# Two transformer blocks on one core: warm products ahead of the head, the second attention's two ends, one gate merged from PSUM, three weight units split by VectorE, and a last tile in column halves

### Which function is being tuned?

```
u = rms_norm(h, norm_mix)
z_pool, q, k, v, g_pool, g_attn = split(u @ w_in)          # 512, 512, 128, 128, 1024, 1024 columns
y_pool = multiscale_pool(z_pool, w_group, pool_scale) @ w_pool_branch   # pooled differences, 4 products of 128x128, a scale
y_attn = windowed_gqa(q, k, v, sink) @ w_attn_branch       # 8 query heads of 64, blocks of 128 tokens, band of 3 blocks
merged = sigmoid(g_pool) * y_pool + sigmoid(g_attn) * y_attn
h = h + merged @ w_out
u = rms_norm(h, norm_ffn)
h = h + (silu(u @ w_ffn_gate) * (u @ w_ffn_up)) @ w_ffn_down
return rms_norm(h, norm_final)
```

### What was edited?

It has six parts. The diff below is cut.

1. **Head.** PE multiplies tiles whose result nobody reads into a PSUM bank: 16 products of 128x128 at the start (on a tile that DVE sets to zero), 8 behind the transposes of tile 0, 6 behind those of tile 1.
2. **Three units.** The low part of the second unit of ffn, q2 and ffn2 is made by DVE behind its last `ht_lo` of the stage, no longer by POOL.
3. **Start of the second attention.** The maxima come out negated in one instruction, in all 16 pairs; the wait for the pool units moves to the first pooling step.
4. **End of the second attention.** The 3 gate pieces that were left stand ahead of the last pair's transposes; 2 pieces of `group` between its two turns; DVE instead of ACT copies the last pair's turned probabilities; ACT makes the high part of the first poolb unit one pair earlier, and the scaled first half `yp_hi` ahead of the last attention copy; `poolb` goes first through the half of the input that comes first.
5. **Last gate.** In the last of the four uses DVE multiplies into PSUM and adds from PSUM into `merged`, in both blocks.
6. **Tail.** The last tile's product is ended by column halves, and DVE's add and ACT's sum of squares go by halves; the second root takes the first half's sum as its bias. DVE's order for the other tiles is add, final, add, final. SP issues the outputs as they come, the last one in two halves, the second of them by ACT.

```diff
+        ALONE_LO = [UNIT0[name] + 1 for name in ("ffn", "q2", "ffn2")]
...
+            for tt in range(NT):
+                sp.wait_ge(y_ready, tt + 1)
+                cc = slice(0, D if tt < NT - 1 else 512)
+                sp.dma_start(xt_out[tt][:, cc], Y[:, tt, cc]).then_inc(out_done, 16)
+            sp.wait_ge(out_done, 16 * (NT + 1))
...
             for n in range(N_UNITS):
-                if DVE_LO0 <= n < DVE_LO1:
+                if DVE_LO0 <= n < DVE_LO1 or n in ALONE_LO:
                     continue
...
                 if k == 0:
                     transposes(k, 1)
+                    idle_products(6, ident)
...
-                    fill(4 if i == 0 else 0 if i == len(pairs2) - 1 else 3)
+                    fill(4 if i == 0 else 3)
                     for h in range(2):
                         pe.wait_ge(a2["probs"], 2 * i + h + 1)
                         if h:
-                            fill(1 if i == len(pairs2) - 1 else 2)
+                            if i + 1 < len(pairs2):
+                                fill(2)
+                            else:
+                                fill_group(2)
                             pe.wait_ge(a2["turned_taken"], 2 * i + 1)
...
-                    fill(2 if i == len(pairs2) - 1 else 3)
+                    if i + 1 < len(pairs2):
+                        fill(3)
...
+                if behind is None:
+                    tt, tok = NT - 1, slice((NT - 1) * P, NT * P)
+                    for c, full in enumerate((half_done, row_full)):
+                        for g in (groups - 2, groups - 1):
+                            for kk in range(2):
+                                wh, wl = rows_of(n0 + g, 2, kk, c * 512, 512)
+                                last = mm3(bank(2 * tt + c), HIh[:, g % RING, kk, tok], HIl[:, 2 * g + kk, tok], wh, wl,
+                                           False, g == groups - 1 and kk == 1)
+                        last.then_inc(full, 1)
...
+            def idle_products(n, tile):
+
+                for i in range(n):
+                    mm(ps[:, 6, 0:P], tile, tile, start=True, stop=True)
+
+            pe.wait_ge(rb_ready, 2)
+            idle_products(16, Y[:, 3, 0:P])
             pe.wait_ge(ident_in, 16)
             transposes(0, 0)
+            idle_products(8, ident)
             first_unit("qk", 0)
...
+            def pooled_unit():
+                n, d = UNIT0["poolb"], USE0["poolb"]
...
+                for use in range(2):
+                    wait_pair(d + use)
+                    for part in range(2):
+                        made = USE0["group"] + part
+                        pe.wait_ge(pair_taken[made % 2], made // 2 + 1)
+                        for c in range(2):
+                            cc = use * 256 + c * P
+                            for k in (2 * part, 2 * part + 1):
+                                last = mm3(bank(2 * ((d + use) % 2) + c), wh[:, k, cc:cc + P], wl[:, k, cc:cc + P],
+                                           YPh[:, k, :], YPl[:, k, :], k == 0, k == 3)
+                    last.then_inc(pair_full, 1)
...
-                for h in range(2):
+                for h in range(2 if i + 1 < len(pairs2) else 0):
                     act.wait_ge(a2["turned"], 2 * i + h + 1)
...
+                if i + 1 == len(pairs2):
+                    pooled_hi(0)
                 act.wait_ge(a2["out"], i + 1)
                 actf(it["out"], bank(7, P), ACT.Copy).then_inc(a2["out_taken"], 1)
-                if i % 2 == 0:
-                    hi(UNIT0["gatep"] + i // 2 + 2)
+                if i % 2 == 0 and i + 2 < len(pairs2) or i == len(pairs2) - 3:
+                    hi(UNIT0["gatep"] + (i + 1) // 2 + 2)
+            pooled_hi(1)
...
+            tt = NT - 1
+            for half in range(2):
+                act.wait_ge(x_ready, NT * 3 + (tt + 1, tt + 3)[half])
+                cc = slice(half * 512, half * 512 + 512)
+                ins = actf(Y[:, tt, cc], Xr[:, tt, cc], ACT.Square, accum_out=stat[:, 51 + 11 * half:52 + 11 * half])
...
+            actf(stat[:, 55:56], stat[:, 62:63], ACT.Sqrt, scale=1.0 / D, bias=stat[:, 63:64]).then_inc(rms_ready, 1)
+            act.wait_ge(y_ready, NT + 1)
+            act.dma_start(out.rearrange("(t p) d -> t p d", p=P)[tt][:, 512:], Y[:, tt, 512:]).then_inc(out_done, 16)
...
+            def alone_lo(n):
+                dve.wait_ge(hi_ready, n + 2)
+                v.tensor_tensor(Wl[:, n % RING, :], raw[:, n % RING, :], f32(Wh[:, n % RING, :]), ALU.subtract).then_inc(lo_dve, 1)
...
+                    elif u == uses - 1:
+                        order(v.tensor_tensor(src, G[:, 2 * u:2 * u + 2, :], src, ALU.mult))
+                        v.tensor_tensor(m, src, m, ALU.add).then_inc(merge_ready, 1)
+                        dve.wait_ge(merge_ready, uses * (k + 1))
+                        dve.sem_inc(pair_taken[d % 2], 1)
+                        merge_lo(k, u - 1, M)
...
-                order(v.reduce_max(stat[:, st:st + 2], LG[:, :, 0:n + 1], AX.X))
-                v.tensor_scalar(stat[:, st + 2:st + 4], stat[:, st:st + 2], -1.0, None, ALU.mult).then_inc(a2["maxima"], 1)
+                v.reduce_max(stat[:, st + 2:st + 4], LG[:, :, 0:n + 1], AX.X, negate=True).then_inc(a2["maxima"], 1)
...
+            dve.wait_ge(a2["out"], len(pairs2) - 1)
+            for h in range(2):
+                dve.wait_ge(a2["turned"], 2 * len(pairs2) - 1 + h)
+                v.tensor_copy(PT2[h][:, 0:2, :].rearrange("p a b -> p (a b)"), bank(6, 2 * P)).then_inc(a2["turned_taken"], 1)
...
+            tt = NT - 1
+            for half in range(2):
+                dve.wait_ge(*((half_done, 5), (row_full, NT * 4))[half])
+                cc = slice(half * 512, half * 512 + 512)
+                v.tensor_tensor(Xr[:, tt, cc], bank(2 * tt + half), Xr[:, tt, cc], ALU.add).then_inc(x_ready, 1)
+                if half == 0:
+                    dve.wait_ge(rms_ready, NT * 4 + tt + 1)
+                    v.tensor_scalar(stat[:, 63:64], stat[:, 51:52], 1.0 / D, EPS, ALU.mult, ALU.add).then_inc(x_ready, 1)
```

More of the change, by code:

```diff
@@ L915, in down @@
                     last.then_inc(down_done, 1)
-                for tt in range(NT):
+                for tt in range(NT if behind is not None else NT - 1):
                     for row, g in enumerate((groups - 2, groups - 1)):
@@ L1372, in _ @@
             gate_work = gates()
-            pair_attention(lambda n: advance(gate_work, n))
-            assert next(gate_work, None) is None
-            pe.wait_ge(pd_ready, 4)
-            n, d = UNIT0["group"], USE0["group"]
-            pe.wait_ge(*low_part(n))
-            for use in range(2):
-                wait_pair(d + use)
-                for c in range(2):
-                    g = 2 * use + c
-                    wh, wl = rows_of(n, UNIT // P, g, 0, P)
-                    last = mm3(bank(2 * ((d + use) % 2) + c), wh, wl, PDh[:, g, :], PDl[:, g, :], True, True)
-                last.then_inc(pair_full, 1)
@@ L1386, in _, with group_pieces @@
-            pe.wait_ge(pair_taken[d % 2], d // 2 + 1)
-            pooled = unit_pieces("poolb", 0, act=(YPh, YPl), kts=4)
-            advance(pooled, 2)
-            pe.wait_ge(pair_taken[(d + 1) % 2], (d + 1) // 2 + 1)
-            advance(pooled, 4 * 4)
+            def group_pieces():
+                n, d = UNIT0["group"], USE0["group"]
+                pe.wait_ge(pd_ready, 4)
+                pe.wait_ge(*low_part(n))
+                for use in range(2):
+                    wait_pair(d + use)
+                    for c in range(2):
+                        g = 2 * use + c
+                        wh, wl = rows_of(n, UNIT // P, g, 0, P)
+                        last = mm3(bank(2 * ((d + use) % 2) + c), wh, wl, PDh[:, g, :], PDl[:, g, :], True, True)
+                        if c:
+                            last.then_inc(pair_full, 1)
+                        yield
@@ L2070, in pair_exponentials, with pooled_hi @@
                          accum_out=stat[:, st + 4 + h:st + 5 + h]).then_inc(a2["exps"], 1)
+            def pooled_hi(u):
+                d = USE0["group"] + u
+                act.wait_ge(pair_full, d + 1)
+                for c in range(2):
+                    g = 2 * u + c
+                    last = actf(YPh[:, g, :], bank(2 * (d % 2) + c), ACT.Copy, scale=pcol("pool_scale", g))
+                last.then_inc(split_hi, 1)
             put_sink(0)
@@ L2767, in _ @@
             normed_tail(0, 1, "ffn_pre")
+            alone_lo(UNIT0["ffn"] + 1)
             for u in range(FF1_GROUPS):
```

61 lines of the change are left out of this document (38 added, 23 removed).

### What did one profiled run look like?

One profiled execution on the slowest core, in us unless ns is written; L12 is line 12 of the kernel. 1 busy time (PEld: TensorE's weight loads), 2 busy tenths in 40 slices (PEclk: granted clock), 3 DMA queues, 4 the chain that ended last, 5 costly groups with the idle time before them and its releaser, 6 DMA issues.

```text
span 1777.1 us, 22126 instructions
## 1 busy us (share of the span) xinstructions
PE 1734.8 (98%) x9338; PEld 1429.4 (80%) x9338; DVE 845.3 (48%) x1223; ACT 724.9 (41%) x1092; POOL 515.0 (29%) x129
## 2 busy tenths in 40 slices
PE   7999999999999999999999999999999999999997
PEld 6897778888887888888888888877778888888886
DVE  3015467998989854251133443527744411123343
ACT  5244544655556452352222223536653522222222
POOL 2442300000000003534444445332344244444442
PEclk9999999999999999999999999999999999999999
DMA  5432231010011124322222222322222222222221
GB/s 188 167 129 72 80 111 57 28 51 25 28 40 36 36 97 152 142 107 95 95 95 95 95 95 95 124 77 72 72 95 95 96 96 104 96 95 95 95 95 71
DMA packets 57093, 159.44 MB, mean 90 GB/s; under 512 B 3455, under 2 KB 35071, under 8 KB 42404
## 3 DMA queue, kind: packets, MB, share of 16 engines
q1 hardware_dynamic: 44556, 135.80, 22.1%
q10 hardware_dynamic: 12440, 22.24, 3.6%
HBM read 150.41 MB, written 9.19 MB: 90 GB/s over the span
## 4 chain that ended last, share of the span: by engine, by line
PE 88%; DVE 5%; ACT 4%; issue 1%; POOL 1%; DMA 0%; ACTq 0%; SPq 0%; DVEq 0%
PE ps L643 25%; PE ps L645 24%; PE ps L644 24%; PE ps L1093 2%; ACT ht_hi L1447 1%; PE ps L1081 1%; PE ps L1173 1%; PE ps L1135 1%; POOL w_lo L634 1%; PE ps L1101 1%; PE ps L1010 1%; PE ps L1125 1%; ACT w_hi L1412 1%; PE ps L1145 1%; PE ps L828 1%
## 5 line engine op out<-in xcount | busy, mean ns | idle before, releaser
L634 POOL TENSOR_TENSOR w_lo<-w_raw,w_hi 128x2048 fp32r<-128x2048 f32 (+2 forms) x125 | 514.7, 4123 | 1232.0 <-ACT w_hi L1412 1208.0
L643 PE MATMUL ps<-ht_hi,w_hi 128*128 128x512 f32 (+1 forms) x1312 | 525.3, 400 | 7.3 <-DVE ht_lo L2173 3.4
L645 PE MATMUL ps<-ht_hi,w_lo 128*128 128x512 f32 (+1 forms) x1312 | 499.6, 381 | 0.0
L644 PE MATMUL ps<-ht_lo,w_hi 128*128 128x512 f32 (+1 forms) x1312 | 498.8, 380 | 0.0
L1412 ACT ACTIVATE w_hi<-w_raw 128x2048 fp32r<-128x2048 f32 x125 | 239.2, 1914 | 453.9 <-PE ps L645 407.8
L643 PEld LDWEIGHTS ps<-ht_hi,w_hi 128*128 128x128 f32 x1312 | 247.7, 189 | 67.9 <-issue 17.7
L645 PEld LDWEIGHTS ps<-ht_hi,w_lo 128*128 128x128 f32 x1312 | 247.4, 189 | 48.7
L644 PEld LDWEIGHTS ps<-ht_lo,w_hi 128*128 128x128 f32 x1312 | 248.4, 189 | 39.5 <-issue 1.9
L2762 DVE TENSOR_TENSOR hid_lo<-hidden,hid_hi 128x1024 fp32r<-128x1024 f32 x27 | 129.3, 4788 | 149.1 <-ACT hid_hi L1988 149.1
L643 PE MATMUL ps<-w_hi,hid_hi 128*128 128x512 f32 x432 | 168.2, 389 | 0.0
L645 PE MATMUL ps<-w_hi,hid_lo 128*128 128x512 f32 x432 | 168.1, 389 | 0.0
(11 more groups left out here) (333 smaller groups left out, 2345.1 us busy)
## 6 DMA issues: line engine op xcount, KB each, us to landing
w_raw<-in_wpack SPq DMA_DIRECT2D x113, 1024.0 KB, 4.8
w_raw<-in_wpack SPq DMA_DIRECT2D x26, 512.0 KB, 5.1
x_res<-in_x SPq DMA_DIRECT2D x4, 512.0 KB, 7.2
gate_back<-gate_dram ACTq DMA_DIRECT2D x2, 1024.0 KB, 6.9
gate<-gate_dram ACTq DMA_DIRECT2D x1, 2048.0 KB, 8.2
x_res<-in_x ACTq DMA_DIRECT2D x1, 2048.0 KB, 7.7
out_x<-y_tok ACTq DMA_DIRECT2D x4, 512.0 KB, 4.0
bias_skewed_dram<-bias_rows_dram ACTq DMA_DIRECT2D x1, 1792.0 KB, 10.9
```

The costliest lines, as they stand in the source:

```text
L634: last = nc.gpsimd.tensor_tensor(Wl[:, slot, cc], raw[:, slot, cc], f32(Wh[:, slot, cc]), ALU.subtract)
L643: mm(dst, wh, ah, start=first, stop=False)
L644: mm(dst, wh, al, start=False, stop=False)
L645: return mm(dst, wl, ah, start=False, stop=last)
```

### How long did it take before?

| | |
|---|---|
| time of 3 runs | 1778.08 us median, 1777.31 to 1779.62 |
| profiled execution | 1778.84 us, of which its span (first to last instruction) 1777.1 us |
| granted TensorE clock, mean | 0.998 |
| PE busy | 1734.8 us (98% of the span) |
| DVE, ACT, POOL busy | 845.3, 724.9, 515.0 us |
| chain that ended last | PE 88%, DVE 5%, ACT 4%, POOL 1%, issue 1% |
| DMA | mean 90 GB/s over the span |

### What did the forecast say?

PE, busy 98% of the span, was taken as the bound. Terms 0.74 + 2.2 + 0.1 + 1.85 + 0.95 + 3.4 = 9.3 us took the profiled 1778.84 to 1769.5, median 1768.8 us; range 1766.8 to 1771.6.

### Did it help?

Run time went down by 0.58%.

The changed kernel takes 1768.43 us, the median of 4 runs (1768.19 to 1768.65), beside 1777.93 for the kernel before (4 runs, 1777.31 to 1779.62). The ratio is 0.9942, its 95% interval 0.9930 to 0.9954: faster, by 9.5 us. The profiled execution of after took 1768.42 us, of which its span is 1766.6; the span of before is 10.5 longer.

What follows compares the result with a forecast made beforehand.

Steps and rivals of the forecast that it cites:

- Head: Start of the kernel: idle products raise PE's clock early, so the second token half starts 0.74 us earlier, bounds 0 and 1.0.
- (b): Head: the clock is not up at 13.12 although PE works, so idle products cost; 1774.2 us, chance 0.05.
- (d): Head: the clock is not up at 13.12 and stays down longer, until 35 us; 1781.6 us, chance 0.02.
- Three units: ffn, q2 and ffn2: all three PE waits for POOL's low parts go, 2.2 us, bounds 1.3 and 2.2.
- Start of the attention: Second attention, pair 0: removing the negation hardly frees the chain; 0.1 us, bounds 0 and 1.2.
- End of the attention: Second attention's end: two long PE waits go, poolb starts earlier, small new waits come; 1.85 us, bounds 0.5 and 2.5.
- Rival (a): Attention's end gives only 0.5 us, as DVE's copies and ACT's moved `w_hi` replace the waits; 1770.1 us, chance 0.12.
- Covered, by half a microsecond: Second attention's end: pair 14's copy behind ACT's `w_hi` comes at 1301.4, before PE asks for it at 1301.9.
- Last gate: Last gate: DVE's add no longer stands for POOL, so PE's wait goes; 0.95 us, bounds 0.5 and 0.95.
- (e): Last gate: `ht_lo` loses the race against POOL's next unit and PE waits 3.2 us; 1772.0 us, chance 0.05.
- Tail: End of the kernel: last tile in halves, other tiles sent earlier; 3.4 us, bounds 2.7 and 4.1.
- Rival (c): Middle of the kernel: what is won is given back at the next wait, only head and tail count; 1774.0, chance 0.06.

Runs made afterwards that it cites:

- the first 16 alone: The changed kernel with only the 16 idle products ahead of the first transposes, the 8 and the 6 removed: 1771.29 us, ratio to before 0.9952.
- the kernel with part 2 alone: The kernel before with one edit, the low parts of the three units made by DVE alone: 1777.15 us beside 1779.66, ratio 0.9986.
- the experiment on the negation: The changed kernel with maxima and negation as two instructions again in the second attention, all else kept: 1770.08 us, ratio to before 0.9949.

### Why was the prediction right, and where a term was not?

The forecast was 1768.8 us, the result 1768.43; the likeliest case came, by the path that was described. That the total is right within 0.4 us is in part luck: the terms are off by up to 0.8 us, in both directions, and before's own median, from which the forecast is counted, moves by 1.7 from chip to chip. Two things in the prediction were wrong as written. All upper bounds add up to 11.95 us, which gives 1766.1 us and not 1766.8. And one of its own signs of being wrong came: a wait above 0.5 us between 1299 and 1315 was to refute it, and PE waited 0.52 there. That sign was set too close to a wait that the prediction itself put at 0.45; the part behind it was worth more than forecast, not less.

What each step turned out to be:

- **Head**, 0.74: the profiled pair shows 0.93, and a scatter as large as that lies around it (above); the mechanism is shown, the size only roughly. The first product did not stay at 13.12 but came at 12.73, and the 30 products ended at 17.45, not at 16.7, since DVE's `ht_lo` stopped them at 15.22. The third transposes stand behind both the products and their tile, so the result is nearly the same: 17.45 for 17.65. Rivals (b) and (d) did not come; the fall of the clock with the first 16 alone shows that (b) was a real danger without the 8 and the 6, and that the argument "17 cold products were enough for the rise before" left out that it can fall again in the gaps.
- **Three units**, 2.2: the waits went, all three, and DVE's 2.29 us were ready in time. The size was off: 3.02. This is the term that was mis-sized most, by taking the idle figures for the time that PE loses. It explains most of the 1.1 us by which the profiled executions differ more (10.4) than forecast (9.3).
- **Start of the attention**, 0.1, with a wait of 1.1 in the place of 0.90: it is 1.15. From the wait ahead of q2's second half to the turned probabilities before takes 1191.71 - 1131.89 = 59.82 us, after 58.61; less the unit's 1.13 that leaves 0.08. Beside the kernel with part 2 alone (1190.43 - 1131.79 = 58.64) it is 0.03: worth nothing, or nearly.
- **End of the attention**, 1.85: 2.11. The new wait was put at 0.45 and is 0.52, DVE's copy at 0.4 and is 0.42; poolb was forecast at 2.1 earlier, and 0.25 to be given back at its third use. Its first product follows the first turned probabilities after 1314.66 - 1191.71 = 122.95 us in before and 1308.48 - 1188.10 = 120.38 in after: 2.57 won up to there, and 2.57 - 2.11 = 0.46 given back behind it. The trace shows two places. The first was not forecast: the second half of `yp_lo` is ready only at 1309.92 + 1.41 = 1311.33, just behind the 12 products of the first; the weight load for it waited 0.35 us, and the products lost 0.20. The second is the one that was: at the third use of `poolb`, where 0.25 was forecast, the products around 1319.82 lost 0.22 us (steps of 0.36 and 0.31 instead of 0.23; before has no such steps there). Rival (a) falls with 2.11. "Covered, by half a microsecond" was the step with the thinnest margin, and the experiment on the negation shows what it hung on.
- **Last gate**, 0.95: 0.80. The idle figure left out the restart (0.27), and the step "PE's bank is needed only after two tiles of `out_proj`" was wrong: PE waited 0.17 us for it at 1358.32, right behind the last product of the gate. The two errors nearly cancel. The race of (e) went DVE's way; the kernel that would lose it was not tried.
- **Tail**, 3.4: 9.51 - 6.26 = 3.25, from 2.11 and 1.14. The landing of half a tile was put at 1.95 us from the queue's own rows and is 2.0.
- Rival (c), what is won in the middle is given back, falls with every one of these.

0.93 + 3.02 + 0.08 + 2.11 + 0.80 + 3.25 = 10.2, of the 10.5 us between the spans; most of the rest (0.27) lies between 23 and 665 us, where nothing was changed. The medians differ by 9.5, as the profiled execution of before lies 0.9 above its median.

### What carries over to other kernels?

A wait of the bounding engine is worth more than its idle figure when it goes (here 0.27 us more each time, a third to over a half of the wait), and a new one costs that much more as well: count waits, not only their length. An instruction moved ahead of another on an in-order engine is free only as long as what releases the second one is early enough; two edits that look separate (the negation, the moved `w_hi`) can be each other's cover, and only undoing them singly, and having a kernel with neither, shows it. Where parts are worth less than the scatter of the runs, measure them as distances between two rows inside one trace, and see in traces of unchanged kernels which stretches repeat well enough for that (here 0.06 us in 572, but 0.9 us in the first 22).

### What did the runs show of the hardware that was not expected?

The clock fell back within the head: full speed in the transposes at 7.07 and 9.27, half speed at 12.96, after an idle 1.16 and 2.60 us with one group of transposes between.

The scatter of about 1 us between executions has more than one place. The head is one: with the same program ACT reads x's second tile at 5.91 to 7.23 us and the second half starts at 21.64 to 22.52. Another lies at 226 us, where ACT waits for a weight to land before it can make `w_hi`, and PE needs what is queued behind it. Timeline of ACT and PE in after, and with the first 16 idle products alone:

```profile
226.15 1.92 ACT L1462 ACTIVATE w_hi<-w_raw 128x2048 fp32r<-128x2048 f32 x1 [1.03 <-DMA w_raw<-in_wpack]
228.81 1.02 PE L1069 MATMUL ps<-work_x,consts 128*128 128x512 f32 x2
```

```profile
228.65 1.91 ACT L1460 ACTIVATE w_hi<-w_raw 128x2048 fp32r<-128x2048 f32 x1 [2.21 <-DMA w_raw<-in_wpack]
231.19 1.10 PE L1067 MATMUL ps<-work_x,consts 128*128 128x512 f32 x2 [0.94 <-ACT rwkv_gate L1744]
```

ACT had waited 1.2 us longer for the weight there, and that turned into a wait of 0.94 us of PE. Against after, PE is 0.60 us late in this kernel behind the head, 1.28 at 136 us (where ACT waited 0.56 us for an earlier weight, at 129.39), 2.38 at 231 and 2.50 at the last product. In the kernel with part 2 alone PE waited 0.45 us at the same place (230.85) and was 1.05 us late against before, 0.56 of it from the head; this is why its profiled span is only 2.0 us shorter than before's while its three stretches give 3.02. So a part of the differences between executions is this transfer and not the edit. Whether it also explains medians isn't shown, as only one execution of each run left a trace; four of the five times of the kernel with the 16 alone are 1770.9 us and above. Why it lands later in some executions stays open.
